# Ten small matmuls on zeros among the first TensorE matmuls of a decoder layer on eight cores

### Which function is being tuned?

```python
h = rms_norm(x, g_mix_pre)
z = h @ w_in                       # 1024 -> 2048
y_a, y_b, y_c, y_d = ...           # four mixers on slices of z
o = jnp.concatenate([y_a, y_b, y_c, y_d], axis=-1) @ w_out
x = x + rms_norm(o, g_mix_post)
f = rms_norm(x, g_ffn_pre)
f = jnp.square(jax.nn.relu(f @ w_up)) @ w_down   # 1024 -> 4096 -> 1024
x = x + rms_norm(f, g_ffn_post)
```

### What does the change do?

In the first four tiles of x, 4, 3, 2 and 1 matmuls on zeros are put behind the raw matmuls of the tile, one behind each of the first 4, 3, 2 or 1 of them: a 128x128 tile of zeros against 128 columns of zeros, float32, into a PSUM bank that nobody reads at that time. One wait is added, for the clearing of those zeros.

```diff
+RESTS = (4, 3, 2, 1)
...
             pe.wait_ge(pool_init, 2)
             keep_warm(WARM[0])
 
+            pe.wait_ge(pool_init, 6)
             for k in range(K):
                 pe.wait_ge(xg_ready, k + 1)
                 for c in range(NATIVE):
...
                     last = PE.matmul(out[:, 0:NX], raw_chunk(c)[:, k, :], y[:, k, :], start=(k == 0), stop=(k == K - 1))
                     if k == K - 1:
                         last.then_inc(chunk_done, 1)
+                    if k < len(RESTS) and c < RESTS[k]:
+                        PE.matmul(side[1][:, 0:P], v_sb[:, NCH, 0:P], v_sb[:, NCH, P:2 * P], start=True, stop=True)
```

### What did one profiled run look like?

The page is one execution under the profiler, slowest core; times in us unless marked ns, Lnnn a source line. Parts: engine busy times, 40 slices in busy tenths (PEclk is TensorE's granted clock), DMA queues, the critical chain, the costliest instruction groups (busy, mean ns, idle before and its releaser), DMA issues.

```text
span 318.1 us, 6427 instructions; the slowest of 8 cores (315.8 to 318.1 us)
## 1 busy us (share of the span) xinstructions
PE 303.1 (95%) x2274; PEld 295.9 (93%) x2274; DVE 172.0 (54%) x304; ACT 149.2 (47%) x260; POOL 75.8 (24%) x71
## 2 busy tenths in 40 slices
PE   8999999999999999999999999999999999999930
PEld 8779999999999999999999999999999999999930
DVE  1436887772449582896656667674443553430051
ACT  3448359524574343795555556463443344420010
POOL 2527967997956050000000000000000000000000
PEclk9888888888888688888888999999999999999985
DMA  6999950343556930699757666669759554000016
GB/s 163 276 335 284 338 177 5 130 132 134 170 121 114 306 100 2 150 261 261 190 148 167 169 185 182 182 185 227 216 133 234 163 149 117 2 2 0 2 35 99
DMA packets 31518, 49.68 MB, mean 156 GB/s; under 512 B 3576, under 2 KB 27648, under 8 KB 28800
## 3 DMA queue, kind: packets, MB, share of 16 engines
q1 hardware_dynamic: 31488, 49.28, 56.2%
HBM read 48.11 MB, written 1.17 MB: 155 GB/s over the span
## 4 chain that ended last, share of the span: by engine, by line
PE 92%; DVE 3%; issue 2%; DVEq 0%; POOL 0%; ACT 0%; ACTq 0%; POOLq 0%
PE bank L854 26%; PE bank L856 26%; PE bank L855 26%; PE bank L921 6%; PE side L903 2%; PE side L887 1%; PE side L896 1%; PE bank L962 1%; DVE xg_lo L781 1%; DVE xsq L843 1%; DVE first_sb L791 1%; DVE xsq L786 1%; PE bank L935 1%; PE bank L1053 1%; PE side L997 0%
## 5 line engine op out<-in xcount | busy, mean ns | idle before, releaser
L854 PE MATMUL bank<-xg_hi,w_hi 128*128 128x260 f32 (+2 forms) x328 | 98.4, 300 | 0.0
L856 PE MATMUL bank<-xg_hi,w_lo 128*128 128x260 f32 (+2 forms) x328 | 97.7, 298 | 0.0
L855 PE MATMUL bank<-xg_lo,w_hi 128*128 128x260 f32 (+2 forms) x328 | 97.5, 297 | 0.0
L856 PE MATMUL bank<-u_hi,w_lo 128*128 128x260 f32 x256 | 72.3, 283 | 0.0
L854 PE MATMUL bank<-u_hi,w_hi 128*128 128x260 f32 x256 | 72.3, 282 | 0.0
L855 PE MATMUL bank<-u_lo,w_hi 128*128 128x260 f32 x256 | 72.1, 282 | 0.0
L854 PEld LDWEIGHTS bank<-xg_hi,w_hi 128*128 128x128 f32 x328 | 68.3, 208 | 0.4 <-issue 0.3
L855 PEld LDWEIGHTS bank<-xg_lo,w_hi 128*128 128x128 f32 x328 | 68.4, 209 | 0.1
L856 PEld LDWEIGHTS bank<-xg_hi,w_lo 128*128 128x128 f32 x328 | 68.3, 208 | 0.0
L453 ACT ACTIVATE w_hi<-raw 128x1024 fp32r<-128x1024 f32 x40 | 41.9, 1052 | 20.1 <-PE bank L856 19.2
L453 ACT ACTIVATE w_hi<-first_sb 128x1024 fp32r<-128x1024 f32 x40 | 42.0, 1054 | 19.8 <-PE bank L856 19.8
(11 more groups left out here) (155 smaller groups left out, 373.4 us busy)
## 6 DMA issues: line engine op xcount, KB each, us to landing
first_sb<-w SPq DMA_DIRECT2D x20, 1024.0 KB, 7.2
raw<-w SPq DMA_DIRECT2D x19, 1024.0 KB, 6.1
first_sb<-first SPq DMA_DIRECT2D x7, 401.0 KB, 8.5
raw_early<-w SPq DMA_DIRECT2D x2, 1024.0 KB, 12.0
raw<-w SPq DMA_DIRECT2D x2, 512.0 KB, 13.0
y<-xsq SPq DMA_DIRECT2D x3, 260.0 KB, 5.2
first_sb<-first SPq DMA_DIRECT2D x1, 328.0 KB, 3.2
y<-xsq SPq DMA_DIRECT2D x2, 130.0 KB, 6.2
```

The source lines that it names most:

```text
L854: PE.matmul(out, a_hi, b_hi, start=first, stop=False)
L855: PE.matmul(out, a_hi, b_lo, start=False, stop=False)
L856: return PE.matmul(out, a_lo, b_hi, start=False, stop=last)
```

### What were the times without the change?

| what | value |
|---|---|
| median of 3 runs | 319.24 us (317.77 to 319.33) |
| the profiled execution's own time | 319.71 us |
| its span, slowest core (core 6) | 318.1 us |
| spans of the 8 cores | 315.8 to 318.1 us |
| mean granted TensorE clock | 0.883 to 0.890 |
| PE busy | 303.1 us (95%) |
| PE's share of the chain of waits | 92% |
| DVE, ACT, POOL busy | 54%, 47%, 24% |

### What happened to the run time?

Change in run time: +0.97%.

The changed kernel takes 321.81 us (321.55 to 322.58, 5 runs) against 319.24 us (317.77 to 319.33, and one of 329.2): 2.57 us more. By these the medians are 318.71 and 321.82 us and the loss is 3.1 us, ratio 1.0097 with a 95% interval of 1.007 to 1.0124.

The account below looks back on a forecast made before the run. The prediction took TensorE as the bound where the change acts. It summed 319.2 us, plus 2.4 us for the added matmuls, minus 0.3 us from a later clock drop, to 321.3 us, with a range from 292 to 322.6 us.

Parts of the forecast that it names:

- the step on the clock: Early raw matmuls: zeros thin the first four tiles' load, the drop comes a few microseconds later, giving back 0.3 us.
- TensorE bounds the stretch of the raw matmuls: Raw matmuls, 7.03 to 22.12 us: TensorE runs without a gap, so ten added matmuls add 2.1 to 2.5 us.
- each added matmul costs 0.21 to 0.25 us: Among the raw matmuls: 128 columns for 290 give 0.25 us at mean pace, about 0.21 us at full clock.
- the wait for the zeros costs nothing: Before the raw matmuls: zeros are written by 2.4 us, before the warming matmuls end at 7.03 us, so no cost.
- a microsecond at the low clock costs 0.19 us: Wherever the clock is 0.81: each microsecond at the full clock instead gives back 0.19 us.
- a run with no fall would come to about 297 us: Whole run: gentler start prevents the fall, 30 us gained, about 24 kept, 2.2 us added; chance 0.35 for faster by over 0.5%.

### Why was the prediction right about the time, and where it missed?

The main cause of the loss (2.57 us by all runs, 3.1 us by those alike in the fall of the clock) is the ten matmuls' own time on the engine that sets the end. Each takes 0.22 us from its start to that of the raw matmul behind it, 2.2 us together. With ten matmuls of that size in those places, on data, and the clock at 1.00 in both kernels, the loss was 1.9 us (ratio 1.0064, 1.0043 to 1.0085). With the change itself and no fall of the clock it was 2.2 us, and with the same zeros among three later tiles 2.1 us.

The predicted time, 321.3 us, is half a microsecond under the measured one, but that closeness is in part luck: the loss by the executions that are alike was 3.1 us where the forecast had 2.1, and the step on the clock failed. The range, 292 to 322.6 us, was wide enough for almost any outcome short of a larger loss.

- That TensorE bounds the stretch of the raw matmuls and has nothing behind it to take the added work up: right in the main. The kernel lost 1.9 to 2.2 us in executions without a fall of the clock and 3.0 to 3.1 us in those with one. At the full clock TensorE does wait in that stretch on some cores (four of eight, in a trace without the zeros).
- That each added matmul costs 0.21 to 0.25 us, by 128 of 290 columns of a raw one: right, 0.22 us.
- That the wait for the zeros costs nothing: right. The first raw matmul starts at 7.12 us, after 7.03 us before, and the constant matmuls ahead of it end at 7.33 us.
- That the clock's fall would come a few microseconds later and give back 0.3 us: this step failed. In both traces of the change the fall came at about 107 us, not 11, so it moved by 96 us; and on balance it gave nothing back. In the traces of the kernel before and after it is 163 us long in either place, and in either place TensorE does about a tenth fewer matmuls under it: 7.63 records in a microsecond for 8.49 early, 7.51 for 8.40 late. So 96 us of full clock were gained at the start and as many lost behind: the up projection starts 7.4 us earlier, zeros included, and everything from there on takes 9.6 us longer. Of the 3.1 us about 1 us lies above the matmuls' own time, and the forecast had no term for it. The likeliest source is a wait of 1.2 us for GpSimd's sums ahead of the normalisation of the output projection, which seven cores of the changed kernel show and none of the kernel before, whose TensorE came there later at the low clock. No run separates this wait from the move of the fall.
- That a microsecond at the low clock costs 0.19 us, and that a run with no fall would come to about 297 us: mis-sized. The clock is 19% lower, but the split matmuls slow by a tenth: at 0.81 one starts every 133 ns (150 us for 1127 records), at 1.00 every 120 ns (150 us for 1247). By the ratio of the clocks 133 ns would become 108 ns, so at 1.00 something other than the clock sets part of the pace; what it is no run shows. The kernel before takes 304.5 to 305.9 us where nothing falls, and 318.3 to 319.6 us where a pair falls, on the same chip. The fall is worth about 14 us, not 24 to 30, and the changed kernel without one takes 307.2 to 307.6 us.

That the zeros are what moves the fall fits the traces but is not shown: the one trace of the kernel before that has a fall shows it at 11 to 15 us on its eight cores, and two traces of the change, on two chips, show it at about 107 us, but no trace of a variant shows a fall. Data in place of zeros were tried on a chip whose clock fell in few executions.

### What carries over to other kernels?

Work added to keep the clock up was paid nearly in full here, on the engine that is the bound (1.9 to 2.2 us for 2.2 us of matmuls), and a low clock that only moved, by 96 us at the same length, paid nothing back. Before pricing a clock, count the matmul records in a microsecond at both levels in the same trace: the ratio of the clocks (0.81) overstated the loss by two, since the rates stood at 0.90. And compare executions core by core where the clock of single cores differs, since the slowest core alone sets the time.

### What did the runs show of the hardware?

The low clock did not last as long as the load. On the two cores shown it came 4.5 us after TensorE's first raw matmul (7.0 and 11.5 us) in the kernel before, and 5.2 us after the up projection's first (102.2 and 107.4 us) in the changed one, so each time soon after TensorE took up dense work. In the changed kernel, though, the raw matmuls at 7.1 us brought no fall. It lasted 163 us in both and 159 us in the execution of the change on another chip, and then went back to 1.00 under matmuls just as dense. Its length is not the same everywhere: in executions without a trace, of 325 to 337 us, some cores had a mean clock from 0.80 to 0.86 or of 0.93 to 0.95, where one low of about 160 us gives 0.88 to 0.89. It struck all eight cores, one die or single pairs of cores: in one execution of the change cores 2 and 3 ran at a mean of 0.888 and 0.881 and the other six at 0.975 to 0.978:

```profile
core 1: 303.4 us, clock 0.977
core 2: 320.2 us, clock 0.888
core 3: 320.3 us, clock 0.881
core 4: 304.4 us, clock 0.975
```

The Trainium skill, "TensorE: Matmul & The Clock Gate", section "Seeing it yourself", tells of a peak-current limiter that takes a whole die to 13/16 of the clock and holds it while the load lasts. The level agrees with the 0.81 here. The other two points do not: a pair fell without the other two cores of its die, and the clock came back after 163 us with TensorE as busy as before; the measurement decides.
